# Two of three partial products in one 512-column matmul, in the gate and up projections

## The chip, the cores and the metric

One core of a Trainium2 chip. The metric is the device time of one execution in microseconds (us).

## The reference

Eight layers in a row on a sequence of 256 tokens with 1024 features, all in float32: a state-space and gated-linear-attention mixer, a SwiGLU feed-forward, latent attention, a SwiGLU, a retention and pooling mixer, a SwiGLU, a conformer convolution, a SwiGLU. Every layer is preceded by an RMS norm and added to the residual. The four feed-forward layers, which the change touches, are each

```python
FFN_HIDDEN = -(-(8 * D_MODEL) // (3 * 256)) * 256      # 2816 = 11 * 256

def rms_norm(x, w):
    y = x * lax.rsqrt(jnp.mean(x * x, axis=-1, keepdims=True) + NORM_EPS)
    return y * w

def swiglu(h, w_gate, w_up, w_down):
    return (jax.nn.silu(h @ w_gate) * (h @ w_up)) @ w_down

x = x + swiglu(rms_norm(x, ffn_norm), w_gate, w_up, w_down)
```

## The kernel before

Five programs are written out, one for each engine (`sp_program`, `pe_program`, `act_program`, `dve_program`, and one for GpSimd). Each engine runs its own in order; they meet only in semaphores. `sig(key, name)` makes an instruction raise a semaphore, `at(name)` is what another engine waits for.

**Weights.** `weight_plan()` cuts all weight matrices into 200 chunks of up to 128x2048 numbers (1 MB), in the order in which they are used. SyncE loads chunk n into one of three slots of `raw`, once `lo` of chunk n-3 has freed the slot. ScalarE's `hi(n)` (L960) copies it to `whi`, rounded to float32r; it waits for the load and for `done` of chunk n-3, for `whi` and `wlo` have three slots too. VectorE's `lo(n)` (L1404) writes the rest, raw - whi, to `wlo`. Activations are split in the same way, into `ahi` and `alo`, two tensors of 12 slots of 128x256. TensorE waits for `lo` of a chunk (`weights(n)`).

**Products.** `mm3` (L399 to L401) adds high x high, high x low and low x high into one place of PSUM, three matmuls. In `stationary` the weights are the loaded operand and 256 columns of activations (the 256 tokens) stream: for each half i of 128 weight columns and each k of 8, one `mm3`. Its two halves fill one PSUM bank of 512 columns. `rows_out` and `moving` do it the other way round, with 512 columns of weights streaming. All of PSUM is eight banks of 128x512.

**A feed-forward stage.** `turn_x` transposes the residual stream `xt` into four banks (`xT{s}.0` to `.3`, banks 0 to 3); ScalarE makes `xhi{s}.k` of it and VectorE `xlo{s}.k`. The row scale of the norm isn't applied to x: VectorE writes it on a diagonal (`ffn.dg`), and TensorE multiplies that with ones (`f.rb`, L678, bank 2), which ScalarE copies to `ffn.rb` (`rb.gone`). Then follow 11 rounds j: a gate chunk, an up chunk, and the down chunk of round j-1. In the order of the engines:

- TensorE: gate j, up j, down j-1. The bank of a gate chunk is 2 * (j % 2), that of an up chunk one more, those of the down sums are 4 to 7 for the whole stage. `claim(name, bank)` waits until the last tenant of the bank is gone.
- VectorE: `lo` of the chunk two after gate j; gate j times the scale, from PSUM to `ffn.gr`; `lo` of the chunk two after up j; up j times the scale to `ffn.ur`; the product h with `ffn.sg`; the low parts of h for its two halves (`hlo`); `lo` of the chunk two after down j-1.
- ScalarE: `hi` of the chunk two after gate j; silu of `ffn.gr` to `ffn.sg`; `hi` of the chunk two after up j; the high parts of h (`hhi`); `hi` of the chunk two after down j-1.

The helpers hide which operation a line is: every activation of ScalarE but `hi` is L964 (`run`), every `tt` of VectorE is L1408, every `ts` L1412, every `stt` L1417. The two ends that the change meets are these:

```python
        ahi = sb("ahi", [P, SLOTS, 256], F32R)
        alo = sb("alo", [P, SLOTS, 256], F32R)
...
            def mm3(out, lh, ll, rh, rl, start, stop):
                e.matmul(out, lh, rh, start=start, stop=False)
                e.matmul(out, lh, rl, start=False, stop=False)
                return e.matmul(out, ll, rh, start=False, stop=stop)
```

Of the kernel before, what the change touches and what calls it, by code (L numbers as in the profile page):

```python
# [14 lines left out]
P = 128  # L15
# [81 lines left out]
class Tally:  # L97
# [14 lines left out]
    def sig(self, key, *names, by=1):  # L112
        n = self.count.get(key, 0) + by
        self.count[key] = n
        for name in names:
            self.value[name] = (self.sems[key], n)
        self.latest[key.split(".")[0]] = (self.sems[key], n)
        return self.sems[key], by

    def at(self, name):  # L120
        return self.value.get(name, (None, 0))
# [52 lines left out]
def cut(ap, a, b=None):  # L174
    if b is None:
        return ap.rearrange("p (a b) -> p a b", a=a)
    return ap.rearrange("p (a b c) -> p a b c", a=a, b=b)
# [115 lines left out]
def build(nc, d_x, d_ws, d_cols, d_c0, d_c1, d_c2, d_gkw2, d_poolw, d_rows, d_pos, d_out):  # L293
    ctx = ExitStack()
    with ctx:
        def sb(name, shape, dt=F32):
            return ctx.enter_context(nc.sbuf_tensor(name, shape, dt))
# [1 line left out]
        raw = sb("raw", [P, NR, CH])  # L299
        whi = sb("whi", [P, NH, CH], F32R)  # L300
        wlo = sb("wlo", [P, NH, CH], F32R)
        ahi = sb("ahi", [P, SLOTS, 256], F32R)
        alo = sb("alo", [P, SLOTS, 256], F32R)
        xt = sb("xt", [P, 2, 1024])
        cols = sb("cols", [P, NCOL])
        c0 = sb("c0", [P, NC0])
# [30 lines left out]
        def bank(name):  # L337
            return banks[spots.get(name, 0)]
# [45 lines left out]
        def pe_program(e):  # L384
            ring = Ring(spots)

            def claim(name, b=None, keep=False):
                b, gone = ring.take(name, b, keep)
                if gone:
                    e.wait_ge(*at(gone))  # L390
                return banks[b]
# [15 lines left out]
            def stationary(key, n, b, done, first=None):  # L407

                wh, wl = weights(n)
                for i in range(2):  # L410
                    for k in range(8):
                        if first is not None and i == 0:
                            e.wait_ge(*at(f"xlo{first}.{k}"))
                        m = mm3(b[:, 256 * i:256 * i + 256], wh[:, k, 128 * i:128 * i + 128],
                                wl[:, k, 128 * i:128 * i + 128], ahi[:, k, :], alo[:, k, :], k == 0, k == 7)
                m.then_inc(*sig(key, done, f"done{n}"))

            def moving(key, n, bs, ncols, k0, done=None, first=None):

# [246 lines left out]
            def ffn_stage(f):  # L666
                s, key = 2 * f + 1, f"pe.ffn{f}"
                ring.turn = 0
                turn_x(key, s, xt, lambda t, c: xname(s, t, c))
                ring.turn = 0  # L670
                for j in range(12):
                    if j < 11:
                        stationary(key, CHUNK[f"gate{f}", j], claim(f"f{f}.g{j}", 2 * (j % 2)), f"f{f}.gm{j}",
                                   s if j == 0 else None)
                        if j == 0:
                            b = claim(f"f{f}.rb", 2)
                            e.wait_ge(*at(f"f{f}.dg"))
                            e.matmul(b[:, 0:256], ones, ffn.dg, start=True, stop=True).then_inc(  # L678
                                *sig(key, f"f{f}.rbm"))
                        stationary(key, CHUNK[f"up{f}", j], claim(f"f{f}.u{j}", 2 * (j % 2) + 1), f"f{f}.um{j}")  # L680
                    if j == 1:
                        bs = open_out(s)
                    if j:
                        s0 = 8 + (2 * (j - 1)) % 4
                        rows_out(key, s, CHUNK[f"down{f}", j - 1], bs, (s0, s0 + 1),
                                 (f"f{f}.hlo{j - 1}.0", f"f{f}.hlo{j - 1}.1"), j == 1, j == 11)
# [265 lines left out]
        def act_program(e):  # L952
            def hi(n):

                if n >= len(PLAN):
                    return
                e.wait_ge(*at(f"raw{n}"))
                if n >= NH:
                    e.wait_ge(*at(f"done{n - NH}"))
                e.activation(whi[:, n % NH, 0:width(n)], raw[:, n % NR, 0:width(n)], ACT.Copy).then_inc(  # L960
                    *sig("act.hi", f"hi{n}"))
# [14 lines left out]
            def fill_x(key, s, gname, g0):  # L976
                for i in range(4):
                    e.wait_ge(*at(f"xT{s}.{i}"))
                    for j in range(2):
                        k = 2 * i + j  # L980
                        run(key, f"xhi{s}.{k}", ahi[:, k, :], bank(f"xT{s}.{i}")[:, 256 * j:256 * j + 256], ACT.Copy,
                            scale=col(gname, g0 + k))
# [161 lines left out]

            def ffn_stage(f):
                s, key = 2 * f + 1, f"act.ffn{f}"
                fill_x(key, s, "ffn_norm" if f < 2 else "ffn_norm_g", 8 * (f % 2))
                late_squares(key, s)
                for j in range(12):
                    if j < 11:  # L1150
                        hi(CHUNK[f"gate{f}", j] + 2)
                        if j == 0:
                            e.wait_ge(*at(f"f{f}.rbm"))
                            run(key, f"f{f}.rb.gone", ffn.rb, bank(f"f{f}.rb")[:, 0:256], ACT.Copy)
                        e.wait_ge(*at(f"f{f}.g{j}.gone"))
                        if j >= 2:
                            e.wait_ge(*at(f"f{f}.h{j - 2}"))
                        run(key, f"f{f}.s{j}", ffn.sg[:, j % 2, :], ffn.gr, ACT.Silu)
                        hi(CHUNK[f"up{f}", j] + 2)
                        e.wait_ge(*at(f"f{f}.h{j}"))  # L1160
                        if j >= 2:
                            e.wait_ge(*at(f"done{CHUNK[f'down{f}', j - 2]}"))
                        for i in range(2):
                            run(key, f"f{f}.hhi{j}.{i}", ahi[:, 8 + (2 * j + i) % 4, :],
                                ffn.hh[:, j % 2, 256 * i:256 * i + 256], ACT.Copy)
                    if j:
                        hi(CHUNK[f"down{f}", j - 1] + 2)
                for c in range(2):
                    squares(key, s + 1, 0, c, 4 + c)
# [225 lines left out]
        def dve_program(e):  # L1395
# [11 lines left out]
            def tt(key, names, out, a, b, op):  # L1407
                e.tensor_tensor(out, a, b, op).then_inc(*sig(key, *names))  # L1408
# [282 lines left out]

            def ffn_stage(f):
                s, key = 2 * f + 1, f"dve.ffn{f}"
                fill_x(key, s, "ffn_norm" if f < 2 else "ffn_norm_g", 8 * (f % 2))
                for t in range(2):
                    sum_squares(key, s, t)
                for t in range(2):
                    e.wait_ge(*at(f"r{s}.{t}"))
                    ts(key, [f"f{f}.dg"], ffn.dg[:, 128 * t:128 * t + 128], ident, st[:, 4 + t:5 + t], ALU.mult)
                for j in range(12):  # L1700
                    if j < 11:
                        lo(CHUNK[f"gate{f}", j] + 2)
                        e.wait_ge(*at(f"f{f}.gm{j}"))
                        e.wait_ge(*at(f"f{f}.s{j - 1}" if j else f"f{f}.rb.gone"))
                        tt(key, [f"f{f}.g{j}.gone"], cut(ffn.gr, 2), cut(bank(f"f{f}.g{j}")[:, :], 2), ffn.rb2, ALU.mult)
                        lo(CHUNK[f"up{f}", j] + 2)
                        e.wait_ge(*at(f"f{f}.um{j}"))
                        own()
                        tt(key, [f"f{f}.u{j}.gone"], cut(ffn.ur, 2), cut(bank(f"f{f}.u{j}")[:, :], 2), ffn.rb2, ALU.mult)
                        e.wait_ge(*at(f"f{f}.s{j}"))  # L1710
                        if j >= 2:
                            e.wait_ge(*at(f"f{f}.hhi{j - 2}.1"))
                        own()
                        tt(key, [f"f{f}.h{j}"], ffn.hh[:, j % 2, :], ffn.sg[:, j % 2, :], ffn.ur, ALU.mult)
                        for i in range(2):
                            slot = 8 + (2 * j + i) % 4
                            e.wait_ge(*at(f"f{f}.hhi{j}.{i}"))
                            tt(key, [f"f{f}.hlo{j}.{i}"], alo[:, slot, :], ffn.hh[:, j % 2, 256 * i:256 * i + 256],
                               f32(ahi[:, slot, :]), ALU.subtract)
                    if j:  # L1720
                        lo(CHUNK[f"down{f}", j - 1] + 2)
                residual(key, s, 0)
                if f == 3:
                    sum_squares(key, 8, 0)
                residual(key, s, 1)
# [556 lines left out]
```

## Time and profile before

| | us |
|---|---|
| median of 3 runs (1363.14 to 1365.8) | 1365.01 |
| the profiled execution | 1364.89 |
| its span, first to last instruction | 1363.1 |
| TensorE busy (matmuls) | 1301.0 |
| VectorE busy | 862.8 |
| ScalarE busy | 652.0 |
| mean granted TensorE clock | 0.990 |

All rows are of one execution. A timeline row is: start in us, duration in us, engine, line, operation, output<-input by the program's names, shape, how often, and in brackets the idle time of the engine before it and what ended it. `pb` is a PSUM bank, `arena` holds all the stages' own tiles (`ffn.gr`, `ffn.ur`, `ffn.sg`, `ffn.hh`, `ffn.rb` here), `st` the small statistics. Matmuls overlap in their records (a 256-column matmul lasts 0.28 us, the next starts 0.12 us after it), so the distance of two starts tells the rate. A gate or an up chunk shows as rows of 256 columns, a down chunk as rows of 512.

### The profile page before, as it was taken

To read this page: it belongs to the slowest core of one execution; us is meant where nothing else is said; L and a number is where in the kernel's file an instruction comes from. 1 tells how busy PE (TensorE), PEld (TensorE's weight loads), DVE (VectorE), ACT (ScalarE), POOL (GpSimd) and SP (SyncE) were. 2 spreads that over 40 slices of the span, in tenths; PEclk is the share of its full clock that TensorE was granted. 3 is DMA by queue.
4 is the path that set the end of the run, shared out by engine and by line. 5 is a ranking of instruction groups with operands and counts; after the bars stand their busy time and mean duration, and the time that the engine had idled before them with its cause. 6 is when DMAs were issued, how large, how long until landed. Compare 5 with 4: busy or idle time off the path is not lost.

```text
span 1363.1 us, 20055 instructions
## 1 busy us (share of the span) xinstructions
PE 1301.0 (95%) x8442; PEld 1181.4 (87%) x8442; DVE 862.8 (63%) x1094; ACT 652.0 (48%) x898; POOL 43.5 (3%) x80
## 2 busy tenths in 40 slices
PE   5999999999999879999999999999998998999997
PEld 5998778999998667999998878999998996999996
DVE  4967565655555776665556766655556896655554
ACT  5765454544444664544445444444446664544443
POOL 0000000000000400000000000000000000000000
PEclk9999999999999989999999999999999998999999
DMA  6453235455454311455555543555554311455551
GB/s 241 155 186 124 98 122 195 146 188 192 187 187 166 138 54 62 156 185 186 186 186 197 185 152 129 189 188 187 185 187 156 113 74 62 155 189 187 200 186 58
DMA packets 30793, 215.33 MB, mean 158 GB/s; under 512 B 3552, under 2 KB 3808, under 8 KB 5488
## 3 DMA queue, kind: packets, MB, share of 16 engines
q1 hardware_dynamic: 30704, 214.05, 43.3%
q8 instruction: 67, 1.10, 0.3%
q14 instruction: 22, 0.18, 0.0%
HBM read 212.99 MB, written 1.05 MB: 157 GB/s over the span
## 4 chain that ended last, share of the span: by engine, by line
PE 89%; DVE 5%; ACT 3%; DMA 1%; issue 1%; POOL 0%; SPq 0%; POOLq 0%; ACTq 0%; DVEq 0%
PE pb L399 27%; PE pb L400 26%; PE pb L401 26%; PE pb L897 3%; PE pb L405 2%; DVE wlo L1404 2%; ACT arena L964 1%; ACT whi L960 1%; ACT ahi L964 1%; PE pb L738 1%; DVE arena L1408 1%; DVE alo L1417 1%; DMA raw<-d_ws 0%; PE pb L515 0%; PE pb L762 0%
## 5 line engine op out<-in xcount | busy, mean ns | idle before, releaser
L1404 DVE TENSOR_TENSOR wlo<-raw,whi 128x2048 fp32r<-128x2048 f32 (+2 forms) x201 | 456.9, 2274 | 271.8 <-ACT whi L960 271.6
L399 PE MATMUL pb<-ahi,whi 128*128 128x256 f32 (+1 forms) x1704 | 486.5, 286 | 7.6 <-DVE alo L1417 5.2
L400 PE MATMUL pb<-alo,whi 128*128 128x256 f32 (+1 forms) x1704 | 483.7, 284 | 0.0
L401 PE MATMUL pb<-ahi,wlo 128*128 128x256 f32 (+1 forms) x1704 | 483.7, 284 | 0.0
L960 ACT ACTIVATE whi<-raw 128x2048 fp32r<-128x2048 f32 (+2 forms) x201 | 380.0, 1892 | 91.7 <-PE pb L401 88.7
L399 PEld LDWEIGHTS pb<-ahi,whi 128*128 128x128 f32 (+1 forms) x1704 | 327.5, 192 | 12.3 <-DVE alo L1417 5.0
L400 PEld LDWEIGHTS pb<-alo,whi 128*128 128x128 f32 (+1 forms) x1704 | 327.5, 192 | 1.6
L401 PEld LDWEIGHTS pb<-ahi,wlo 128*128 128x128 f32 (+1 forms) x1704 | 327.4, 192 | 0.1
L399 PE MATMUL pb<-whi,ahi 128*128 128x512 f32 (+1 forms) x754 | 297.4, 394 | 12.4 <-DVE alo L1417 6.0
L400 PE MATMUL pb<-wlo,ahi 128*128 128x512 f32 (+1 forms) x754 | 294.0, 390 | 0.0
L401 PE MATMUL pb<-whi,alo 128*128 128x512 f32 (+1 forms) x754 | 293.6, 389 | 0.0
L399 PEld LDWEIGHTS pb<-whi,ahi 128*128 128x128 f32 x754 | 142.8, 189 | 44.2 <-issue 9.4
L401 PEld LDWEIGHTS pb<-whi,alo 128*128 128x128 f32 x754 | 142.6, 189 | 29.8
L400 PEld LDWEIGHTS pb<-wlo,ahi 128*128 128x128 f32 x754 | 142.8, 189 | 26.2
L964 ACT ACTIVATE arena<-arena 128x512 f32<-128x512 f32 (+5 forms) x75 | 47.1, 632 | 191.3 <-DVE arena L1408 179.9
L1408 DVE TENSOR_TENSOR arena<-pb,arena 128x512 f32<-128x512 f32 x115 | 79.5, 691 | 82.1 <-PE pb L401 62.2
L964 ACT ACTIVATE ahi<-arena 128x256 fp32r<-128x256 f32 x96 | 35.3, 411 | 181.9 <-DVE arena L1408 181.7
L964 ACT ACTIVATE arena<-pb 128x512 f32<-128x512 f32 (+1 forms) x72 | 37.3, 543 | 86.8 <-PE pb L401 45.4
L1417 DVE SCALAR_TENSOR_TENSOR arena<-arena,cols 128x256 f32<-128x256 f32 x170 | 70.6, 482 | 6.0 <-ACT arena L964 5.2
L1408 DVE TENSOR_TENSOR arena<-arena 128x512 f32<-128x512 f32 (+3 forms) x99 | 61.3, 628 | 10.1 <-DVE arena L1408 1.4
L405 PE MATMUL pb<-c,arena 128*128 128x128 f32 (+1 forms) x286 | 42.8, 295 | 22.3 <-ACT arena L964 14.5
L405 PEld LDWEIGHTS pb<-c,arena 128*128 128x128 f32 (+1 forms) x286 | 36.7, 150 | 27.5 <-issue 15.0
(113 smaller groups left out, 691.5 us busy)
## 6 DMA issues: line engine op xcount, KB each, us to landing
raw<-d_ws SPq DMA_DIRECT2D x196, 1024.0 KB, 4.8
raw<-d_ws SPq DMA_DIRECT2D x3, 768.0 KB, 4.1
arena<-d_c SPq DMA_DIRECT2D x1, 1060.0 KB, 5.1
xt<-d_x SPq DMA_DIRECT2D x2, 512.0 KB, 3.8
arena<-d_rows SPq DMA_DIRECT2D x2, 512.0 KB, 5.0
out<-arena SPq DMA_DIRECT2D x2, 512.0 KB, 2.6
raw<-d_ws SPq DMA_DIRECT2D x1, 640.0 KB, 4.4
c<-d_c SPq DMA_DIRECT2D x1, 385.0 KB, 6.0
```

Of the source, the lines that this page charges most:

```text
L399: e.matmul(out, lh, rh, start=start, stop=False)
L400: e.matmul(out, lh, rl, start=False, stop=False)
L401: return e.matmul(out, ll, rh, start=False, stop=stop)
L405: return e.transpose(out, a, ident[0:k, 0:k])
L738: m = e.matmul(b[:, nk * h:nk * h + nk], T.qT[0:96, h0 + h, 128 * t:128 * t + 128], T.kT[0:96, h0 + h, 0:nk], start=True, stop=True)
L897: m = e.matmul(b[:, 0:256], T.diag[:, tap[0] % NG, :], T.up[:, ft, w:w + 256], start=w == 31 - ON_PE[ft], stop=w == 30)
L960: e.activation(whi[:, n % NH, 0:width(n)], raw[:, n % NR, 0:width(n)], ACT.Copy).then_inc(*sig("act.hi", f"hi{n}"))
L964: e.activation(out, a, func, **kw).then_inc(*sig(key, *([name] if name else [])))
L1404: e.tensor_tensor(wlo[:, n % NH, 0:width(n)], raw[:, n % NR, 0:width(n)], f32(whi[:, n % NH, 0:width(n)]), ALU.subtract).then_inc(*sig("dv ...
L1408: e.tensor_tensor(out, a, b, op).then_inc(*sig(key, *names))
L1417: e.scalar_tensor_tensor(out=out, in0=a, scalar=s, in1=b, op0=op0, op1=op1).then_inc(*sig(key, *names))
```

## The change

`ahi` and `alo` become the two halves of one tensor `both`, so that the high and the low part of a slot lie side by side. In the gate and up projections of all four feed-forward stages, `stationary` is replaced by a new function `paired`: for each half i and each k, the high part of the weights meets both parts of the activations in one matmul of 512 columns, and the low part of the weights meets the high part of the activations in one of 256. A half now takes a bank of its own: columns 0 to 255 hold high x high, columns 256 to 511 the two corrections. ScalarE copies the corrections to SBUF, VectorE adds the two, half by half, and then multiplies by the scale from SBUF. Gate halves take banks 0 and 1, up halves 2 and 3, in every round. The other uses of `stationary` (in the first mixer and in the convolution stage) stay.

```diff
-        ahi = sb("ahi", [P, SLOTS, 256], F32R)
-        alo = sb("alo", [P, SLOTS, 256], F32R)
+        both = sb("both", [P, SLOTS, 512], F32R)
+        ahi, alo = both[:, :, 0:256], both[:, :, 256:512]
...
+            def paired(key, n, names, spot, done, first=None):
+                wh, wl = weights(n)
+                for i in range(2):
+                    b = claim(names[i], spot + i)
+                    for k in range(8):
+                        fs = slice(128 * i, 128 * i + 128)
+                        if first is not None and i == 0:
+                            e.wait_ge(*at(f"xlo{first}.{k}"))
+                        e.matmul(b[:, :], wh[:, k, fs], both[:, k, :], start=k == 0, stop=k == 7,
+                                 skip_group_check=True)
+                        m = e.matmul(b[:, 256:512], wl[:, k, fs], ahi[:, k, :], start=False, stop=k == 7,
+                                     skip_group_check=True)
+                    m.then_inc(*sig(key, f"{done}.{i}", *([f"done{n}"] if i else [])))
...
 # TensorE, ffn_stage
-                        stationary(key, CHUNK[f"gate{f}", j], claim(f"f{f}.g{j}", 2 * (j % 2)), f"f{f}.gm{j}",
-                                   s if j == 0 else None)
+                        paired(key, CHUNK[f"gate{f}", j], [f"f{f}.g{j}.{i}" for i in range(2)], 0, f"f{f}.gm{j}",
+                               s if j == 0 else None)
                         if j == 0:
                             b = claim(f"f{f}.rb", 2)
...
-                        stationary(key, CHUNK[f"up{f}", j], claim(f"f{f}.u{j}", 2 * (j % 2) + 1), f"f{f}.um{j}")
+                        paired(key, CHUNK[f"up{f}", j], [f"f{f}.u{j}.{i}" for i in range(2)], 2, f"f{f}.um{j}")
...
 # ScalarE, ffn_stage
+                def corrections(name, done, out):
+                    for i in range(2):
+                        e.wait_ge(*at(f"{done}.{i}"))
+                        run(key, f"{name}.{i}.fix", out[:, 256 * i:256 * i + 256], bank(f"{name}.{i}")[:, 256:512], ACT.Copy)
...
                         hi(CHUNK[f"gate{f}", j] + 2)
+                        if j:
+                            own()
+                        corrections(f"f{f}.g{j}", f"f{f}.gm{j}", ffn.gr)
                         if j == 0:
                             e.wait_ge(*at(f"f{f}.rbm"))
                             run(key, f"f{f}.rb.gone", ffn.rb, bank(f"f{f}.rb")[:, 0:256], ACT.Copy)
-                        e.wait_ge(*at(f"f{f}.g{j}.gone"))
+                        e.wait_ge(*at(f"f{f}.g{j}"))
...
                         hi(CHUNK[f"up{f}", j] + 2)
+                        if j:
+                            e.wait_ge(*at(f"f{f}.h{j - 1}"))
+                        corrections(f"f{f}.u{j}", f"f{f}.um{j}", ffn.ur)
                         e.wait_ge(*at(f"f{f}.h{j}"))
...
 # VectorE, ffn_stage
+                def add_halves(name, out):
+                    for i in range(2):
+                        v = out[:, 256 * i:256 * i + 256]
+                        e.wait_ge(*at(f"{name}.{i}.fix"))
+                        tt(key, [f"{name}.{i}.gone"], v, v, bank(f"{name}.{i}")[:, 0:256], ALU.add)
...
                         lo(CHUNK[f"gate{f}", j] + 2)
-                        e.wait_ge(*at(f"f{f}.gm{j}"))
-                        e.wait_ge(*at(f"f{f}.s{j - 1}" if j else f"f{f}.rb.gone"))
-                        tt(key, [f"f{f}.g{j}.gone"], cut(ffn.gr, 2), cut(bank(f"f{f}.g{j}")[:, :], 2), ffn.rb2, ALU.mult)
+                        add_halves(f"f{f}.g{j}", ffn.gr)
+                        if j == 0:
+                            e.wait_ge(*at(f"f{f}.rb.gone"))
+                        own()
+                        tt(key, [f"f{f}.g{j}"], cut(ffn.gr, 2), cut(ffn.gr, 2), ffn.rb2, ALU.mult)
                         lo(CHUNK[f"up{f}", j] + 2)
-                        e.wait_ge(*at(f"f{f}.um{j}"))
+                        add_halves(f"f{f}.u{j}", ffn.ur)
                         own()
-                        tt(key, [f"f{f}.u{j}.gone"], cut(ffn.ur, 2), cut(bank(f"f{f}.u{j}")[:, :], 2), ffn.rb2, ALU.mult)
+                        tt(key, [], cut(ffn.ur, 2), cut(ffn.ur, 2), ffn.rb2, ALU.mult)
```

## Rows read from the trace of the kernel before

**Rows 1.** The page: busy shares, the chain that ended last, the load of a chunk.

```profile
PE 1301.0 (95%) x8442; PEld 1181.4 (87%) x8442; DVE 862.8 (63%) x1094; ACT 652.0 (48%) x898; POOL 43.5 (3%) x80
...
PE 89%; DVE 5%; ACT 3%; DMA 1%; issue 1%; POOL 0%; SPq 0%; POOLq 0%; ACTq 0%; DVEq 0%
PE pb L399 27%; PE pb L400 26%; PE pb L401 26%; PE pb L897 3%; PE pb L405 2%; DVE wlo L1404 2%; ACT arena L964 1%; ACT whi L960 1%; ACT ahi L964 1%; PE pb L738 1%; DVE arena L1408 1%; DVE alo L1417 1%; DMA raw<-d_ws 0%; PE pb L515 0%; PE pb L762 0%
...
raw<-d_ws SPq DMA_DIRECT2D x196, 1024.0 KB, 4.8
```

**Rows 2.** Windows, body of the first feed-forward stage: busy time, clock, DMA share.

```profile
246.00:420.00 174.00, 174.00 (x1243) 164.76 (x1242) 100.75 (x86) 71.58 (x65) 0.00 (x0) 1.00 0.51 186
```

**Rows 3.** The waits of TensorE, 236 to 440 us: total, times, longest.

```profile
PE pb L399 <- DVE alo L1417: 1.7, 2, 1.0
```

**Rows 4.** TensorE's timeline: a down chunk, then two chunks of gate and up.

```profile
263.59 0.40 PE L399 MATMUL pb<-whi,ahi 128*128 128x512 f32 x1
...
264.98 0.39 PE L399 MATMUL pb<-whi,ahi 128*128 128x512 f32 x1
...
268.83 0.39 PE L401 MATMUL pb<-whi,alo 128*128 128x512 f32 x1
269.06 0.28 PE L399 MATMUL pb<-ahi,whi 128*128 128x256 f32 x1
269.17 0.28 PE L400 MATMUL pb<-alo,whi 128*128 128x256 f32 x1
...
280.57 0.40 PE L399 MATMUL pb<-whi,ahi 128*128 128x512 f32 x1
```

**Rows 5.** TensorE's timeline in the attention stage: matmuls of 160 columns.

```profile
441.37 0.28 PE L401 MATMUL pb<-whi,alo 128*128 128x160 f32 x1
...
446.40 0.28 PE L401 MATMUL pb<-whi,alo 128*128 128x160 f32 x1
```

**Rows 6.** TensorE's timeline at the opening of the first feed-forward stage.

```profile
240.03 0.38 PE L399 MATMUL pb<-ahi,whi 128*128 128x256 f32 x1 [1.02 <-DVE alo L1417]
240.25 0.28 PE L400 MATMUL pb<-alo,whi 128*128 128x256 f32 x1
...
245.89 0.59 PE L678 MATMUL pb<-arena,c 128*128 128x256 f32 x2
246.13 0.47 PE L399 MATMUL pb<-ahi,whi 128*128 128x256 f32 x1
246.43 0.28 PE L400 MATMUL pb<-alo,whi 128*128 128x256 f32 x1
```

**Rows 7.** ScalarE's timeline at the same opening.

```profile
242.32 1.96 ACT L960 ACTIVATE whi<-raw 128x2048 fp32r<-128x2048 f32 x1
```

**Rows 8.** VectorE's timeline at the same opening.

```profile
239.10 3.23 DVE L1417 SCALAR_TENSOR_TENSOR alo<-pb,cols,ahi 128x256 fp32r<-128x256 f32 x8 [0.80 <-ACT ahi L964]
```

**Rows 9.** Lines by form, whole kernel: busy us, mean ns, idle before.

```profile
L1408 DVE TENSOR_TENSOR arena<-arena 128x512 f32<-128x512 f32 x61 | 42.0, 692 | 8.4 <-DVE arena L1408 1.4 <-ACT arena L964 1.1
...
L964 ACT ACTIVATE arena<-pb 128x256 f32<-128x256 f32 x17 | 6.5, 385 | 31.6 <-PE pb L575 20.6 <-PE pb L678 9.0 <-PE pb L865 1.9
...
L1408 DVE TENSOR_TENSOR arena<-arena,pb 128x256 f32<-128x256 f32 x8 | 3.1, 417 | 1.3 <-PE pb L897 1.3
```

**Rows 10.** ScalarE's timeline in one round of the first stage.

```profile
275.74 0.63 ACT L964 ACTIVATE arena<-arena 128x512 f32<-128x512 f32 x1 [4.50 <-DVE arena L1408]
...
282.95 1.91 ACT L960 ACTIVATE whi<-raw 128x2048 fp32r<-128x2048 f32 x1
286.30 1.92 ACT L960 ACTIVATE whi<-raw 128x2048 fp32r<-128x2048 f32 x1 [1.44 <-PE pb L401]
```

**Rows 11.** VectorE's timeline in the same round.

```profile
280.77 0.69 DVE L1408 TENSOR_TENSOR arena<-pb,arena 128x512 f32<-128x512 f32 x1 [0.27 <-PE pb L401]
...
282.77 0.76 DVE L1408 TENSOR_TENSOR alo<-arena,ahi 128x256 fp32r<-128x256 f32 x2 [0.48 <-ACT ahi L964]
284.89 2.29 DVE L1404 TENSOR_TENSOR wlo<-raw,whi 128x2048 fp32r<-128x2048 f32 x1 [1.35 <-ACT whi L960]
```

## The prediction

> **What bounds the kernel.** I read the page's busy shares and its chain first. TensorE is busy 95% of the span, VectorE 63%, ScalarE 48% [rows 1], and the chain that ended last lies 89% on PE, with the three lines of `mm3` (L399 to L401) taking 79% between them. So what counts is time on TensorE, and stalls of it. Next I cut out the body of one feed-forward stage with the windows: from 246 to 420 us TensorE is busy all of 174.00 us at a granted clock of 1.00, VectorE 100.75 and ScalarE 71.58 [rows 2]. The waits of TensorE over that whole stage, opening included, are 1.7 us [rows 3]. There are four such stages, each 11 gate and 11 up chunks, so 88 chunks are touched.
>
> A mean matmul duration is no price here: the durations overlap. The price is the pitch, start to start, from the timeline [rows 4]. Gate and up chunks: from 269.06 to 280.57 us there are 96 matmuls of 256 columns in 11.51 us, 0.1199 us each, 5.755 us a chunk. A down chunk: 263.59 to 269.06 us, 24 matmuls of 512 columns in 5.47 us, 0.2279 each. Inside it the first six (263.59 to 264.98) have 0.2317, the next 17 (264.98 to 268.83) 0.2265. The step from 256 to 512 columns costs 0.1066 us by the 0.2265, which is 2.4 GHz, so both widths carry the same fixed part: 0.1199 - 256/2400 = 0.0132 us, and 0.2265 - 512/2400 = 0.0132 us. It goes with the instruction, not with its columns.
>
> **The change on TensorE.** Per (half, k) step it turns three instructions of 256 columns into one of 512 and one of 256: the same 768 columns, one instruction and one weight load fewer. By the rows a step falls from 3 x 0.1199 = 0.3597 to 0.2279 + 0.1199 = 0.3478 us, so 0.0119 us less. There are 88 x 16 = 1408 steps: 16.8 us less. I take the mean of a whole down chunk for the 512. With 0.2265 it would be 0.0133 and 18.7 us; with the value of the first six, which follow the change of width (and all 512s do now), 0.0080 and 11.3 us.
>
> Is a weight load the limit of the 256 pitch rather than a fixed part? The 160-column matmuls answer: 45 pitches from 441.37 to 446.40 us are 0.1118 each [rows 5], far above their columns' 0.067, so about 0.112 is what a pair costs when the load of the weights bounds it. That lies under 0.1199 and under 0.2279, so both matmuls of the new pair still hide a load.
>
> The trace has no alternation of the two widths, so the pair's pitch is bounded. On the good side one of the two fixed parts goes too, 0.0132 x 1408 = 18.6 us more gain; on the bad side stands 0.2317 for the 512, 11.3 us in all. Where the stream does change width, at 269.06 it goes on at 0.11 us, and after 263.59 at 0.2317 [rows 4], so no load is laid bare.
>
> Here a rule speaks against the change. The row is the fixed 0.0132 us of each instruction [rows 4]. The Trainium skill, TensorE: Matmul & The Clock Gate, Back-to-back issue gap, gives a gap of N/2.4 ns plus 2.5 ns on the warm clock, so an instruction less would give only 2.5 ns; by it the steps would save 1408 x 0.0025 = 3.5 us, against 16.8 by the rows. The same section warns that loads and matmuls together set the spacing, and the rows measure exactly such pairs.
>
> **The opening of each stage.** `up` halves now take banks 2 and 3 from the first round on, and `f.rb` sits in bank 2. So the first up matmul must wait for `rb.gone`, a ScalarE copy; before, up went to bank 1 and did not. Work it out at 240 us [rows 6]. Gate 0 has 48 matmuls from 240.03 to 245.89; with the new pitches (16 x 0.0119 = 0.19, and the start is unchanged) the two rb matmuls start at about 245.70, and end 0.59 us later at 246.29. ScalarE is free from 244.28 (hi of 1.96 us from 242.32) [rows 7]. It does the copy of half 0, then that of half 1 after the last gate matmul ends, about 245.85; a 128x256 PSUM to SBUF copy is 0.385 us [rows 9], so to 246.24. Then rb's copy from 246.33 to 246.71, and TensorE starts up 0.05 us later, as it does after `xlo1` (VectorE's first two from 239.10 end about 239.98, TensorE starts 240.03) [rows 6, 8]: 246.77. Without the wait it would start at 245.70 + 0.24 = 245.94. The stall is 0.83 us, less the 0.1 that the first matmul behind fp32 loses today (246.13 to 246.43 is 0.30, after a wait it is 0.22 [rows 6]): 0.75 us. Four stages: 3.0 us lost. From nothing, if something else covers it, to 6 us, if ScalarE's copies run slower or in an unlucky order.
>
> The claim of banks 0 and 1 at once, instead of 0 alone, asks for `xT.1.gone` (`xlo3`), but only at half 1, 2.8 us later. It costs nothing: the eight `xlo` take 3.23 us from 239.10 [rows 8], and TensorE reaches k = 7 at 240.03 + 7 x 0.35 = 242.5, after the last at 242.33.
>
> **The evacuation.** Per chunk ScalarE gets two copies of 128x256 (0.385 each) and VectorE two adds of the kind PSUM with SBUF, 128x256 (0.417 each); its multiply stays, now from SBUF, at 0.69 as 128x512 [rows 9]. Per round of about 17 us that is 1.54 us on ScalarE and 1.67 us on VectorE. A round (269.06 to 286.04) today fills VectorE with 3 x 2.29 + 2 x 0.69 + 0.69 + 0.76 = 9.7 us, so 11.4 of 16.6 after. Neither becomes the bound. All of it is hidden by TensorE's stream, if the order in the queues allows it. The copies and adds of half 0 run while half 1 is computed; behind the chunk's end are one copy, one add and the multiply.
>
> What waits behind them is the next splitting. ScalarE's in-order queue has `hi` of the next gate behind silu, and `hi` of the next up behind `hhi`. Today the up chunk ends at 280.57, the multiply starts at 280.77, `hi` behind the product and `hhi` runs from 282.95 to 284.86, `lo` from 284.89 to 287.18 [rows 10, 11]. TensorE needs that `lo` after the down chunk and the gate chunk, at 286.04 + 5.76 = 291.8: 4.6 us of slack. After the change the gate path is 0.04 + 0.385 + 0.1 + 0.417 = 0.94 us longer: silu from 276.7 instead of 275.74, its `hi` to 279.2, `lo` to 281.5. Only behind that `lo` come the two up adds, to 282.35, and the multiply from 282.45. From there to `hi` are 2.18 us as today (280.77 to 282.95): `hi` 284.63 to 286.54, `lo` to 288.9. That is 1.7 us later than today, with TensorE 0.2 to 0.4 us earlier: about 2.5 us of slack left. The down chunk's `hi` moves from 286.30 to 286.6, its `lo` ends about 291.2, and it is not needed before 297. Loads: a raw slot is refilled after its `lo` and lands in 4.8 us [rows 1], so 288.9 + 4.8 = 293.7, and its `hi` comes at about 300. At a stage's end the last down chunk needs the first `hlo` one down chunk, 5.47 us, after the last up chunk; in the round shown it ends 282.77 + 0.38 - 280.57 = 2.6 us after [rows 11], so 4.3 with the 1.7, and still fits. I cost all of this at nothing; if the cover were gone, a late `lo` would stall TensorE by its delay in each of 44 rounds.
>
> **The sum.** The profiled execution took 1364.89 us (span 1363.1 and 1.8 around it), beside the median of 1365.01, so they agree to 0.1 us. 1364.9 - 16.8 + 3.0 = 1351.1 us, 1.0% faster. What a measurement of this kernel can tell from no change is about 0.2%, 2.7 us.
>
> **Rivals.** (A) The pair keeps little of the gain: in the alternation the 512 carries more even than 0.2317. It is a wash from a step pitch of 0.3576 us (0.0021 x 1408 = 3.0 us, the openings' loss). For it: the 512s after a change of width have the longer pitch [rows 4]. Against: two widths, each in long streams, show the same 0.0132. Time 1361 to 1366, chance 0.07. (The gap rule of the Trainium skill's page on TensorE, named above, would land here too: 1364.9 - 3.5 + 3.0 = 1364.4 us.) (B) Slower: weight loads are laid bare at each change of width. The row for a load not hidden is the first matmul after a wait, 0.22 against 0.12 [rows 6], so 0.10 a time: 1408 x 0.10 = 141 us, about 1492 us. It decides from 0.0098 us a step ((16.8 - 3.0) / 1408). Against it speak both changes of width [rows 4]. Chance 0.03. (C) Slower: the longer way through ScalarE and VectorE makes `lo` late. It needs 2.5 us beyond my reckoning before anything stalls, and 13.8 / 44 = 0.31 us of stall a round to eat the gain; if each late step of the queue cost 1 us a round, 1351 + 44 = 1395 us. Against: [rows 10, 11]. Chance 0.04. (D) One fixed part more goes: 1351.1 - 18.6 = 1332.5 us; chance 0.05. My own forecast: 0.81.
>
> **The numbers.** My case alone spans 1348 (512 at 0.2265, half the stall) to 1360 (512 at 0.2317 with 6 us of stalls: 1364.9 - 11.3 + 6 = 1359.6). With the rivals at both sides, 1346 to 1360 leaves about 2 in 10 out. Faster by over 0.2% (under 1362.3): 0.88; within: 0.06; slower: 0.06.
>
> **What would show it.** In the changed profile: 512 pitch 0.228 and 256 pitch 0.120 in turn, a chunk in 5.56 us instead of 5.755; a feed-forward body 3.9 us shorter and TensorE without waits in it; a wait of L678's successor on a ScalarE copy, about 0.75 us four times; VectorE's `lo` up to 1.7 us later against the up chunk's end, still before its use; the granted clock at 1.00 in the body. I am wrong if the new pair's pitch is over 0.352 or under 0.345, if TensorE waits on `wlo` in the rounds, or if the opening costs more than 1.5 us.

## The result, and the profile after

The changed kernel takes 1360.1 us (median of 10 runs, 1357.06 to 1362.34) against 1364.7 (10 runs); the ratio is 0.9953, with an interval of 0.9931 to 0.9975. So it is faster, by 0.25 to 0.7%. The two medians differ by 4.6 us and the ratio stands for 6.4 (3.4 to 9.4), where 13.8 were forecast; 1360.1 lies just beyond the forecast's range of 1346 to 1360. The profiled execution took 1360.02 us with a span of 1358.2.

The page of the changed kernel, busy shares and the chain by line, against [rows 1]:

```profile
PE 1295.7 (95%) x7034; PEld 1106.1 (81%) x7034; DVE 920.8 (68%) x1270; ACT 712.7 (52%) x1074; POOL 43.3 (3%) x80
...
PE pb L428 24%; PE pb L399 15%; PE pb L401 14%; PE pb L400 14%; PE pb L430 12%; PE pb L913 3%; PE pb L405 2%; DVE wlo L1432 2%; ACT arena L980 1%; DVE arena L1436 1%; ACT both L980 1%; DVE both L1445 1%; PE pb L754 1%; ACT whi L976 1%; PE pb L531 0%
```

TensorE has 8442 - 7034 = 1408 matmuls fewer, exactly those counted. ScalarE and VectorE are busy 61 and 58 us more, and TensorE bounds the kernel as before. L428 is now the matmul of 512 columns, L430 that of 256.

The stages tell where the time went. From the first gate matmul of the first stage to the transposes behind its last down chunk it was 427.32 - 240.03 = 187.29 us; now it is 426.60 - 240.93 = 185.67, 1.62 less. The second and the third stage give 1.64 less, the last 1.44 (to its last matmul): four stages make 6.3 us less. The two profiled executions differ by 4.9 us only; the other 1.4 was lost outside the stages: the first stage starts 0.9 us later. In this execution the clock granted between 150 and 165 us is 0.89, with TensorE busy all 15.00 us; in the one of before, and in a second one of the changed kernel (below), it is 1.00.

```profile
150.00:165.00 15.00, 15.00 (x63) 9.28 (x62) 8.32 (x15) 3.91 (x9) 0.90 (x2) 0.89 0.21 72
```

That is the windows view of the changed kernel with the columns of [rows 2]: engine by engine busy time, then the granted clock, the DMA share and GB/s. 1.00 is 2.4 GHz, and 0.89 a stretch that was partly at 1.2.

Now the rounds. TensorE's timeline of the changed kernel, a gate and an up chunk and the down chunk behind them, against [rows 4]:

```profile
270.00 0.39 PE L428 MATMUL pb<-both,whi 128*128 128x512 f32 x1
270.23 0.28 PE L430 MATMUL pb<-both,wlo 128*128 128x256 f32 x1
...
281.17 0.28 PE L430 MATMUL pb<-both,wlo 128*128 128x256 f32 x1
281.29 0.40 PE L399 MATMUL pb<-whi,both 128*128 128x512 f32 x1
...
286.57 0.39 PE L401 MATMUL pb<-whi,both 128*128 128x512 f32 x1
286.80 0.39 PE L428 MATMUL pb<-both,whi 128*128 128x512 f32 x1
```

The two chunks take 281.29 - 270.00 = 11.29 us for 32 steps, 0.3528 us a step. Before it was 11.51, 0.3597. The forecast said 0.3478, or 11.13 for the two. The down chunk takes 5.51 instead of 5.47. All 36 pairs of the rounds that follow a down chunk, nine in each of the four stages, measure 11.29. Over these 36, from each start to the next, a 512 takes 0.2360 us on average and a 256 takes 0.1168. The forecast priced them at 0.2279 and 0.1199: the 512 is longer by 0.0081 and the 256 shorter by 0.0031, which leaves 0.0050 for the step.

The opening, on TensorE and then on ScalarE, against [rows 6] and [rows 7]:

```profile
240.93 0.47 PE L428 MATMUL pb<-both,whi 128*128 128x512 f32 x1 [1.06 <-DVE both L1445]
...
246.66 0.59 PE L694 MATMUL pb<-arena,c 128*128 128x256 f32 x2
247.81 0.47 PE L428 MATMUL pb<-both,whi 128*128 128x512 f32 x1 [0.56 <-ACT arena L980]
```

```profile
246.85 0.81 ACT L980 ACTIVATE arena<-pb 128x256 f32<-128x256 f32 x2 [1.46 <-PE pb L430]
```

From rb's matmuls to the next one are 1.15 us; before it was 0.24. ScalarE's two copies in a row, the gate's second half and rb, stand there as worked out, and TensorE waits for the second.

Behind this opening come 48 steps in a row (up 0, gate 1, up 1), before the first down chunk:

```profile
248.24 0.40 PE L428 MATMUL pb<-both,whi 128*128 128x512 f32 x1
248.47 0.28 PE L430 MATMUL pb<-both,wlo 128*128 128x256 f32 x1
...
264.54 0.39 PE L399 MATMUL pb<-whi,both 128*128 128x512 f32 x1
```

Without the first, these are 47 steps in 264.54 - 248.24 = 16.30 us, 0.3468 each. It is the same alternation of 512 and 256 columns, with no wait in it and the clock at 1.00 as in the rounds, and it runs at the shorter pace in three of the four stages (the whole run takes 16.73 us) and at 0.353 in the last (17.03). So the alternation has two paces, and 0.3468 is one fixed part of 0.0132 us less than the 0.3597 of before.

Last, the waits of TensorE over the first stage (236 to 440 us), against [rows 3], and VectorE in a round, against [rows 11]:

```profile
PE pb L428 <- DVE both L1445: 1.1, 1, 1.1
PE pb L399 <- DVE both L1445: 0.7, 1, 0.7
PE pb L428 <- ACT arena L980: 0.6, 1, 0.6
```

```profile
280.28 2.29 DVE L1432 TENSOR_TENSOR wlo<-raw,whi 128x2048 fp32r<-128x2048 f32 x1 [2.50 <-ACT whi L976]
282.49 0.75 DVE L1436 TENSOR_TENSOR arena<-arena,pb 128x256 f32<-128x256 f32 x2
283.27 1.52 DVE L1436 TENSOR_TENSOR arena<-arena 128x512 f32<-128x512 f32 x2
285.27 0.76 DVE L1436 TENSOR_TENSOR both<-arena,both 128x256 fp32r<-128x256 f32 x2 [0.48 <-ACT both L980]
287.38 4.49 DVE L1432 TENSOR_TENSOR wlo<-raw,whi 128x2048 fp32r<-128x2048 f32 x2 [1.35 <-ACT whi L976]
```

No wait lies in a round: TensorE is busy 177.00 of 177.00 us between 248 and 425. The up chunk ends at 281.29, and `lo` of the next one ends at about 287.38 + 2.25 = 289.6, 1.7 us later behind it than before (287.18 - 280.57 = 6.6), as forecast. It is needed at 286.80 + 5.64 = 292.4: 2.8 us of slack, where 2.5 were reckoned. The adds, the multiply and the product stand in the order that was worked out.

So the evacuation costs no time and the opening costs about what was forecast. The step's pitch in the rounds is what fell short, and the experiments ask why.

### The profile page after: what moved, and what is told of

It is laid out like the page before. It is cut to its first block, busy times and chain, and to the rows that moved or that the text cites. A ratio compares the mean times of both kernels' runs of the same rounds, so it can differ in the third digit from the quotient of the medians.

```text
span 1358.2 us, 17587 instructions
## 1 busy us (share of the span) xinstructions
PE 1295.7 (95%) x7034; PEld 1106.1 (81%) x7034; DVE 920.8 (68%) x1270; ACT 712.7 (52%) x1074; POOL 43.3 (3%) x80
## 4 chain that ended last, share of the span: by engine, by line
PE 89%; DVE 5%; ACT 3%; issue 1%; POOL 0%; DMA 0%; SPq 0%; POOLq 0%; ACTq 0%; DVEq 0%
PE pb L428 24%; PE pb L399 15%; PE pb L401 14%; PE pb L400 14%; PE pb L430 12%; PE pb L913 3%; PE pb L405 2%; DVE wlo L1432 2%; ACT arena L980 1%; DVE arena L1436 1%; ACT both L980 1%; DVE both L1445 1%; PE pb L754 1%; ACT whi L976 1%; PE pb L531 0%
## 5 line engine op out<-in xcount | busy, mean ns | idle before, releaser
L428 PE MATMUL pb<-both,whi 128*128 128x512 f32 x1408 | 498.4, 398 | 6.5 <-DVE both L1445 4.3
L430 PE MATMUL pb<-both,wlo 128*128 128x256 f32 x1408 | 394.9, 280 | 0.0
L428 PEld LDWEIGHTS pb<-both,whi 128*128 128x128 f32 x1408 | 264.4, 188 | 73.3 <-issue 5.1
L399 PE MATMUL pb<-whi,both 128*128 128x512 f32 (+1 forms) x754 | 298.0, 395 | 11.2 <-DVE both L1445 5.3
L401 PE MATMUL pb<-whi,both 128*128 128x512 f32 (+1 forms) x754 | 294.1, 390 | 0.0
L400 PE MATMUL pb<-wlo,both 128*128 128x512 f32 (+1 forms) x754 | 293.5, 389 | 0.0
L430 PEld LDWEIGHTS pb<-both,wlo 128*128 128x128 f32 x1408 | 265.8, 189 | 1.4
L980 ACT ACTIVATE arena<-pb 128x256 f32<-128x256 f32 (+1 forms) x248 | 103.5, 426 | 252.1 <-PE pb L430 171.8
L399 PEld LDWEIGHTS pb<-whi,both 128*128 128x128 f32 x754 | 142.7, 189 | 44.7 <-issue 8.6
L401 PEld LDWEIGHTS pb<-whi,both 128*128 128x128 f32 x754 | 142.4, 189 | 30.9
L400 PEld LDWEIGHTS pb<-wlo,both 128*128 128x128 f32 x754 | 142.8, 189 | 27.1
L399 PE MATMUL pb<-both,whi 128*128 128x256 f32 (+1 forms) x296 | 86.2, 291 | 3.1 <-DVE wlo L1432 2.4
L400 PE MATMUL pb<-both,whi 128*128 128x256 f32 (+1 forms) x296 | 84.5, 285 | 0.0
```

What stands on the lines that cost most here:

```text
L428: e.matmul(b[:, :], wh[:, k, fs], both[:, k, :], start=k == 0, stop=k == 7, skip_group_check=True)
L430: m = e.matmul(b[:, 256:512], wl[:, k, fs], ahi[:, k, :], start=False, stop=k == 7, skip_group_check=True)
L980: e.activation(out, a, func, **kw).then_inc(*sig(key, *([name] if name else [])))
```

## The experiments

Ratios are each against the kernel before on the same chip. "Pair" is the time of a gate and an up chunk in a round, from the timeline.

**Where the opening's wait goes.**

```diff
-                            b = claim(f"f{f}.rb", 2)
+                            b = claim(f"f{f}.rb", 3)
```

> The changed kernel with f.rb in bank 3 instead of bank 2, so that the first half of up 0 need not wait for ScalarE's copy of it; nothing else. If the opening wait costs what the trace of the changed kernel shows (rb to the next matmul 1.15 us against 0.24 before, 0.9 us in each of four stages), the time falls by 3.6 us, to about 1356.5. If the wait is only moved (half 1 of up 0 waits instead, or gate 1 starts late), nothing changes: 1360. A side reading: the step of 512 + 256 columns has 0.347 us in the run that follows the opening wait in three of the stages and 0.353 in all later rounds; if the wait brings about the shorter pitch, those runs show 0.353 here, and 0.2 us a stage is lost again.

1358.16 us, ratio 0.9954 (0.9939 to 0.9969). TensorE's timeline of this kernel:

```profile
243.95 0.59 PE L694 MATMUL pb<-arena,c 128*128 128x256 f32 x2
244.19 0.58 PE L428 MATMUL pb<-both,whi 128*128 128x512 f32 x1
244.61 0.28 PE L430 MATMUL pb<-both,wlo 128*128 128x256 f32 x1
```

The gap is 0.24 us again, the wait is gone and none came in its place, and the stage takes 184.78 us, 0.89 less. Of this the wait is about 0.8: the gap gives 0.92, the first matmul behind it takes 0.11 more, and gate 0 happened to go at the shorter pace here, which is worth 0.10. Four times 0.89 is 3.6 us; the whole time can't confirm it, for the medians differ by 2 us and the intervals overlap. The side reading: the run of 48 steps behind the opening takes 16.83 us here, with 0.42 for its first matmul and 0.3467 for each of the 47 steps behind it, in all four stages. So it isn't the wait that makes the short pitch.

**TensorE's saving undone, all else changed.**

```diff
-                        e.matmul(b[:, :], wh[:, k, fs], both[:, k, :], start=k == 0, stop=k == 7,
-                                 skip_group_check=True)
+                        e.matmul(b[:, 0:256], wh[:, k, fs], ahi[:, k, :], start=k == 0, stop=k == 7,
+                                 skip_group_check=True)
+                        e.matmul(b[:, 256:512], wh[:, k, fs], alo[:, k, :], start=False, stop=k == 7,
+                                 skip_group_check=True)
```

> The changed kernel with TensorE's saving undone: three matmuls of 256 columns again (high x high into columns 0 to 255, the two corrections into 256 to 511), while banks, copies and adds stay as changed. Theory: evacuation costs TensorE nothing in the rounds, only the opening wait is lost. Then a chunk is 5.755 us again and the time is that of the kernel before + 3.6 = 1368.5 us. Rival: part of what the change lost comes from the longer way through ScalarE and VectorE; then it is above 1370, with waits of TensorE on lo in the rounds.

1369.77 us, ratio 1.0040 (1.0025 to 1.0055). TensorE's timeline of this kernel:

```profile
269.63 0.28 PE L428 MATMUL pb<-both,whi 128*128 128x256 f32 x1
...
281.14 0.40 PE L399 MATMUL pb<-whi,both 128*128 128x512 f32 x1
```

The pair is 11.51 us as before the change, and the stage 188.05 us, 0.76 above 187.29: the opening, forecast at 0.75. In the windows TensorE is busy 179.00 of 179.00 us between 248 and 427, so the added copies and adds cost no time in the rounds, and the joined tensor costs nothing either. The theory held (1368.5 expected), and the rival, waits in the rounds, falls: TensorE has none there.

**Is the 512 over the joined tensor slower by itself?**

```diff
-                        m = e.matmul(b[:, 256:512], wl[:, k, fs], ahi[:, k, :], start=False, stop=k == 7,
+                        m = e.matmul(b[:, :], wl[:, k, fs], both[:, k, :], start=False, stop=k == 7,
```

> The changed kernel with the second matmul of a step widened to 512 columns as well: low weights meet both parts of the activations (this adds the low x low product, which neither kernel computes). All of gate and up is then one uniform stream of 512-column matmuls over the joined tensor. Theory 1 (change of width costs): pitch 0.2265, as in the down chunks; a step 0.453, 1408 x 0.100 = 141 us more than changed, about 1501. Theory 2 (512 columns of the joined activations are slower by themselves): pitch 0.233 or more, a step 0.466 or more, about 1519.

1498.01 us. TensorE's timeline of this kernel:

```profile
275.62 0.39 PE L428 MATMUL pb<-both,whi 128*128 128x512 f32 x1
275.85 0.39 PE L430 MATMUL pb<-both,wlo 128*128 128x512 f32 x1
...
290.13 0.39 PE L399 MATMUL pb<-whi,both 128*128 128x512 f32 x1
...
295.57 0.39 PE L428 MATMUL pb<-both,whi 128*128 128x512 f32 x1
```

The pair is 14.51 us for 64 matmuls, 0.2267 each. And the down chunk behind it is 5.44 us, 24 x 0.2267: its first six have lost their 0.2317 of [rows 4], which they had behind 256-column matmuls. So the longer pitch belongs neither to the operand nor to the down chunk; it shows only where 512s follow 256s. That it comes with every such change isn't shown: behind the opening the stream alternates at 0.3468 a step, which is what both widths take unmixed (0.2267 + 0.1199 = 0.3466). The extra instructions and their columns cost 1498 - 1360 = 138 us, near the 141 of theory 1.

**The widths apart, eight by eight.**

```diff
                         e.matmul(b[:, :], wh[:, k, fs], both[:, k, :], start=k == 0, stop=k == 7,
                                  skip_group_check=True)
+                    for k in range(8):
+                        fs = slice(128 * i, 128 * i + 128)
                         m = e.matmul(b[:, 256:512], wl[:, k, fs], ahi[:, k, :], start=False, stop=k == 7,
                                      skip_group_check=True)
```

> The changed kernel with the eight 512-column matmuls of a half first and then its eight of 256 columns, same products, same banks. Theory 1, the change of width costs: each width then has the pitch of its own stream (0.2265 and 0.1199), a step 0.3464 instead of 0.353, 88 x 16 x 0.0066 = 9 us less than the changed kernel, about 1351. Theory 2, the 512-column matmul that streams both parts of the activations is slower by itself: its pitch stays near 0.233 and the time at 1360.

1357.69 us, ratio 0.9948 (0.9930 to 0.9966). TensorE's timeline of this kernel, half a chunk each two rows:

```profile
273.83 2.00 PE L428 MATMUL pb<-both,whi 128*128 128x512 f32 x8
275.67 1.12 PE L432 MATMUL pb<-both,wlo 128*128 128x256 f32 x8
276.62 2.00 PE L428 MATMUL pb<-both,whi 128*128 128x512 f32 x8
```

Eight 512s take 1.84 us, 0.230 each, eight 256s 0.95, 0.119 each. The pair is 11.15. That is most of the way from 11.29 to the 11.09 of unmixed streams (32 x 0.3466), but the 512s still pay 0.03 us behind each run of 256s, like the down chunk in [rows 4]. Theory 1 overstated the whole (1351 expected): besides this, the first gate chunk loses 0.65 us in each stage, because its first eight 512s now run against `xlo`, one every 0.4 us, with no 256s between.

**Groups of two.**

```diff
-                    for k in range(8):
+                    for k0 in range(0, 8, 2):
                         fs = slice(128 * i, 128 * i + 128)
...
+                        for k in (k0, k0 + 1):
...
-                        m = e.matmul(b[:, 256:512], wl[:, k, fs], ahi[:, k, :], start=False, stop=k == 7,
...
+                        for k in (k0, k0 + 1):
+                            m = e.matmul(b[:, 256:512], wl[:, k, fs], ahi[:, k, :], start=False, stop=k == 7,
```

> The changed kernel with two 512-column matmuls, then two of 256 (k by twos). If the cost is one for each change of width (0.0066 us), it halves: a pair of gate and up chunks 11.29 - 0.11 = 11.18 us. If it is a cost of every 512 that comes within six after a 256, it stays: 11.29, with both 512s of a group at about 0.232.

1350.07 us (two runs), ratio 0.9886 (0.9842 to 0.9930). TensorE's timeline of this kernel:

```profile
268.30 0.62 PE L429 MATMUL pb<-both,whi 128*128 128x512 f32 x2
268.75 0.40 PE L432 MATMUL pb<-both,wlo 128*128 128x256 f32 x2
...
279.43 0.40 PE L399 MATMUL pb<-whi,both 128*128 128x512 f32 x1
```

The pair is 11.14 us (mean of 36; 11.13 by these rows), the down chunk 5.45, the stage 183.97. The step is 0.3480. That it equals the forecast's 0.3478 is chance: the widths still alternate, the 512s take 0.2328 and the 256s 0.1152, and the two differences from the prices cancel. Per change of width to 512 it is less than half of the extra in ones: (11.14 - 11.09) / 16 = 0.003 us against 0.0062. One price for each change would have given 11.18.

**The correction into the other half of the bank.**

```diff
-                        m = e.matmul(b[:, 256:512], wl[:, k, fs], ahi[:, k, :], start=False, stop=k == 7,
+                        m = e.matmul(b[:, 0:256], wl[:, k, fs], ahi[:, k, :], start=False, stop=k == 7,
```

> The changed kernel with the 256-column matmul (low weights x high activations) added into columns 0 to 255 of the bank instead of 256 to 511, so not into the columns that the 512 just wrote last; the sum of the two halves is the same. If the longer pitch of the 512s comes from adding so soon onto columns just written, the pair of chunks falls from 11.29 to 11.09 us (16 x 2 x 0.3466). If it hangs on the widths alone, it stays at 11.29.

1360.35 us, ratio 0.9951 (0.9928 to 0.9974). The pair is 11.29 (270.49 to 281.78 us): where in the bank the columns lie makes no difference to the pair.

**The changed kernel again**, with no edit:

> The changed kernel as it is, on the same chip as the other three, for comparison: 1360 us, ratio 0.995 to 0.997, stages of 185.7 us.

1359.49 us (12 runs), ratio 0.9956 (0.9934 to 0.9978); its profiled execution took 1357.24. Pairs of 11.29, but the run behind the opening takes 17.02 us in all four stages where the first profile had 16.73 in three. The same code has two paces there, 0.3467 and 0.353 a step. In the rounds, behind a down chunk, only 0.353 was seen, in all 36 pairs of this profile too.

**One change of width to 512 in a round.** f.rb in bank 3, and both halves of a chunk sorted by width: gate wide first, up narrow first. Gate 0 keeps the order of the changed kernel.

```diff
...
+                order = (narrow, wide) if low_first else (wide, narrow)
+                for step, product in enumerate(order):
+                    for i in range(2):
+                        if step == 0:
+                            claim(names[i], spot + i)
+                        for k in range(8):
+                            m = product(i, k, step == 0)
+                        if step:
+                            m.then_inc(*names_of(i))
```

> The changed kernel with f.rb in bank 3 and, from up 0 on, the products of a chunk sorted by width over both its halves: gate chunks do all sixteen 512-column matmuls and then all sixteen of 256, up chunks the 256s first, so that the stream goes from 256 to 512 columns once a round (inside up) instead of 32 times. Theory 1 (each change from 256 to 512 columns costs about 0.03 us, spread over the next six): a round is 32 x 0.2265 + 32 x 0.1199 + 5.44 + 0.03 = 16.55 us against 16.80 in the changed kernel, so a stage 2.6 us shorter, and 0.9 at its opening: 182.2 us against 185.67, the whole kernel 14 us less than changed, about 1346. Rival: both halves' evacuation now starts only at the chunk's end, and the next lo comes too late; then TensorE waits on wlo or alo in the rounds and the stage is above 184.

1348.58 us, ratio 0.9879 (0.9852 to 0.9906). TensorE's timeline of this kernel, a round:

```profile
268.01 3.79 PE L423 MATMUL pb<-both,whi 128*128 128x512 f32 x16
271.64 4.00 PE L427 MATMUL pb<-both,wlo 128*128 128x256 f32 x32
275.47 3.82 PE L423 MATMUL pb<-both,whi 128*128 128x512 f32 x16
...
284.56 3.79 PE L423 MATMUL pb<-both,whi 128*128 128x512 f32 x16
```

A round is 284.56 - 268.01 = 16.55 us, as theory 1 had it, against 16.80 in the changed kernel (270.00 to 286.80). Its two chunks take 11.11 us of it. The stage is 182.76 us, where 182.2 were expected, and the whole 1348.6, where it was about 1346. No wait in the rounds: TensorE is busy 174.00 of 174.00 us between 248 and 422.

**Twos and bank 3, fours and bank 3.** The edits are those above, for the fours with `range(0, 8, 4)` and `range(k0, k0 + 4)`.

> Groups of two together with f.rb in bank 3. The two effects lie in different places, so they should add: stages of 183.97 - 0.89 = 183.1 us, four of them 17 us under the kernel before: about 1348, the same as one_change_a_round. If instead the shorter pitch of the groups needs the opening wait, the stages stay near 184.

> Groups of four 512s and four 256s, f.rb in bank 3. With the groups of two the pair of chunks took 11.13 us, with groups of eight 11.18. If a change to 512 costs more the longer the run of 256s before it (0.003 us after two, 0.03 after eight), four lie between: 11.13 to 11.18. If the cost were one price for each change, fours would be halfway better than twos, 11.11.

Twos: 1349.3 us, ratio 0.9881 (0.9855 to 0.9906), stages of 183.15 us: the two effects add. Fours: 1357.42 us, ratio 0.9937 (0.9911 to 0.9963); the pair is 11.20, outside both bounds that were given. (The 11.18 for groups of eight in that expectation should read 11.15.) TensorE's timeline with fours:

```profile
266.58 1.07 PE L429 MATMUL pb<-both,whi 128*128 128x512 f32 x4
267.49 0.64 PE L432 MATMUL pb<-both,wlo 128*128 128x256 f32 x4
267.96 1.09 PE L429 MATMUL pb<-both,whi 128*128 128x512 f32 x4
268.89 0.63 PE L432 MATMUL pb<-both,wlo 128*128 128x256 f32 x4
```

The four 512s behind the down chunk take 0.91 us, those behind four 256s 0.93. The orders side by side, in us, as means over the 36 pairs that follow a down chunk:

| order | a 512 | a 256 | step | pair |
|---|---|---|---|---|
| one and one (the changed kernel) | 0.2360 | 0.1168 | 0.3528 | 11.29 |
| groups of two | 0.2328 | 0.1152 | 0.3480 | 11.14 |
| groups of four | 0.2316 | 0.1184 | 0.3500 | 11.20 |
| groups of eight | 0.2293 | 0.1191 | 0.3483 | 11.15 |
| one change to 512 a round | 0.2275 | 0.1198 | 0.3473 | 11.11 |
| unmixed (both_512, three_256) | 0.2267 | 0.1199 | 0.3466 | 11.09 |
| one and one, short pace behind the opening | 0.2300 to 0.2319 | 0.1149 to 0.1167 | 0.3467 | 11.09 for 32 steps |

No single price for a change of width fits these, and the last row shows that the same order can cost nothing over unmixed streams.

## Why the prediction was wrong

The direction came out, and so did the openings and the evacuation. The size didn't: the pitch of the 512s in the rounds was priced too low, and the down chunks, 1.3 us longer in all, were in no term. Point by point, by its own steps:

- **What bounds the kernel**: right. TensorE's stream decides, in 88 chunks.
- **The fixed part goes with the instruction**: right in kind. With three 256s the pair is 11.51 us, with the change 11.29; at the short pace behind the opening a step has lost 0.3597 - 0.3467 = 0.0130 us, the whole fixed part of 0.0132. In the rounds only half of that arrives, 0.0069. The Trainium skill, TensorE: Matmul & The Clock Gate, Back-to-back issue gap, has for a matmul by itself a gap of N/2.4 ns plus 2.5 ns. By it the pair would lose an estimated 0.08 us (32 x 0.0025). The trace doesn't agree with it for these pairs of load and matmul, which lose 0.22.
- **The term of the sum that failed: the 512's pitch in the alternation.** I priced a step at 0.2279 + 0.1199 = 0.3478 us. It measures 0.3528. So 1408 steps save 9.7 us, not 16.8. The 512 in it measures 0.2360, above the 0.2317 of the bad bound, and the 256 measures 0.1168, under its price. The warning stood in the rows: the six 512s that follow 256s have 0.2317, and in the new stream every 512 follows a 256. I named that value as the bad bound and took the mean of a whole down chunk, in which 18 of 24 matmuls are far from any change. Uniform 512s take 0.2267 also over the joined tensor, and the down chunk behind them loses its first six of 0.2317; with one change to 512 a round the kernel takes 1348.6 us. That shows that the extra needs changes of width, and what it costs. It doesn't show that a change of width is enough: the same alternation ran at 0.3467 a step behind the opening. The step measured in the rounds is beyond the bound too, 0.3528 against 0.3516, which is 1.7 us; it passes the 0.352 that the prediction named as a sign of being wrong.
- **The bound on the good side**, one more fixed part gone, wasn't approached by any arrangement: the best pairs measure 11.11 (one change to 512 a round), the short pace and unmixed streams 11.09.
- **The opening**: right. 0.76 us a stage was measured with TensorE's saving undone, about 0.8 with the wait taken away, 0.75 forecast.
- **The evacuation costs nothing**: right, with 2.8 us of slack left instead of 2.5, and no wait in the rounds.
- **The rest**: 1408 x 0.0069 = 9.7, less 3.0 for the openings, less 1.3 for the down chunks, which are 0.03 to 0.05 us longer each behind the alternation, plus 0.9 for the 141 steps at the short pace, is 6.3 us, as the stages show. The profiled execution lost 1.4 outside them, 0.9 of it before the first stage, where the stretch of lower clock lies; that the clock made these 0.9 is argued from the rows, and a second profile of the same kernel without that stretch took 1357.24 us.
- **The signs**: a body "3.9 us shorter" should by the forecast's own price have read 4.0 (21 chunks of 0.19); 2.4 came.
- **The range**: its end of 1360 was worked out with 0.2317 for the 512 and 6 us of stalls. About 3 came, so that the result lies so near to this end doesn't confirm that reckoning.
- **The rivals**: (A) had the mechanism: the 512 carries more than 0.2317 in the alternation (0.2360). Its size didn't come: its point of no gain, 0.3576, wasn't reached, and 1360.1 us is under its 1361 to 1366. (B) to (D) did not come.

What stays open is why the alternation costs time in the rounds, and why so unevenly by group length: 0.006 us a change in groups of one, 0.003 of two, 0.014 of four ((11.20 - 11.09) / 8). Also open is what sets the pace: behind a down chunk it was always 0.353 a step, behind the opening 0.3467 in some executions and 0.353 in others, with the same code and the same granted clock of 1.00. The groups may differ in the same way, each at a pace that it happens to enter; no run tells. Place in the bank, operand and opening wait are excluded; nothing else was tried.

## What to carry to other kernels

Price a new stream by rows in the same order of shapes, not by the mean of a uniform stream: where a few rows behind a change of shape are longer, and the edit makes every instruction stand behind such a change, those rows are nearer to the price than the mean is. Here they were still too low: 0.3516 a step by them, 0.3528 measured. Joining two matmuls that share a weight load into a wider one can pay the fixed part of one instruction, 0.013 us here, and paid 0.007 in the rounds, where the widths alternate; so look next at the order of widths and at which banks the halves take. An equal number isn't an equal cause: groups of two met the forecast's step with both of its terms off. Sorting the products by width and moving one small tile to a bank that is claimed later took the gain from 4.6 us to 16 (1348.6 us).

## What the runs showed of the hardware

The pitch of float32r matmuls, each with its own weight load, depends on the neighbours: 0.2267 us for 512 columns among its like, 0.229 on average in runs of eight behind eight of 256, and 0.236 in the alternation of the rounds, where in turn the 256s take 0.117 instead of 0.120. A step of both is 0.3528 us there and 0.3480 in twos. The same alternation also ran at 0.3467, the sum of both widths unmixed: 47 steps behind the opening in 3 of 4 stages of the changed kernel's first profile, in none of its second, and in all 4 with `f.rb` in bank 3.
